# A stream of weights laid out by partition in place of block by block

## Chip, cores and metric

The kernel runs on all 8 cores of one Trainium2 chip, one program with other data on each core. The metric is device time in microseconds (us) of the slowest core. Before the change the median of 2 runs is 514.31 us (514.0 to 514.63).

## What is computed

One hybrid decoder layer over 512 tokens of width 2048, all in float32:

```
h = RMSNorm(x)
[qA,kA,vA,zA, qB,kB,vB,zB, gA,gB] = h @ W_in
yA = MoBA(qA,kA,vA; T5 bias) * silu(zA)      (8 heads x 128)
yB = Retention(qB,kB,vB) * silu(zB)          (8 heads x 128)
x += (sigmoid(gA) * yA@W_A + sigmoid(gB) * yB@W_B) @ W_o
x += sigmoid(RMSNorm(x) @ W_pg) * (p @ W_pp)
out = RMSNorm(x)
```

Each core makes 64 of the 512 output rows. Nothing is exchanged between cores, so each core reads nearly every weight of the layer once, and each is given its own input tensors.

## The kernel before

**The stream.** The host cuts all the weights into 292 blocks of 128 x 1024 float32 (512 KB each) in the order in which the program uses them (`stream_blocks`, `WEIGHTS`, with `W_OF` giving a block's number). They are the input `w_stream`, of shape [292, 128, 1024]: a block is 512 KB of consecutive memory, and its row for partition p is 4 KB of it. Eight blocks of x transposed (`x_t`) and eight of x (`x_n`), of the same size and also consecutive, are mixed into the stream. So 308 blocks of 512 KB, 161.5 MB in all, are read by each core, and a few small loads beside them.

**The queue.** SyncE (SP) issues every one of these loads (L711 to L723), in the order of `QUEUE`, one DMA per block onto one hardware queue. Each block lands in a slot of SBUF of 4 KB per partition. Before it issues, SP waits until the slot's former block has been used (`slot_empty`, L687 to L709), mostly on `step_done`, which TensorE counts up with the last matmul of a step. The slots let the loads run ahead of their use.

**The work.** TensorE goes through a written-out plan (L906 on). The kinds of step that use a block are:

- `keys`: a block of keys' weights, split into a high and a low part by ScalarE and VectorE, against x transposed in three passes (L772 to L774);
- `own`: a block against the core's own 64 rows, as two matmuls side by side on the two halves of TensorE's columns (L782 and L783), after a wait for the block's own semaphore (`raw_wait`, L810);
- `fold` (L844) and `val` (L895): keys' and values' weights of the attention branches.

The last 128 microseconds hold only `own` steps of the branches' outputs (`a0` to `b1`), of `W_o` (`out0`, `out1`) and of the gate (`gate0`, `gate1`), then a short tail: the gate's tanh, the last norm and the store of the result (L754).

Planned times inside the plan (`BLOCK_LONG = 1.57` per block, and others) set the order of steps on the host. The change touches none of them.

Of the kernel before, what the change touches and what calls it, by code (L numbers as in the profile page):

```python
# [307 lines left out]
W_OF = {(e[0],) + e[2:]: w for w, e in enumerate(WEIGHTS)}  # L308
# [127 lines left out]
def hybrid_block(nc, w_stream, x_t, x_n, x_tok, p_own, gains, g_final, rel_bias, c_onehot, c_mask, c_turn, c_turn_own,  # L436
# [45 lines left out]
    turn_sb, _ = place("turn_sb", [P, 2, S])  # L482
    cos_sb, sin_sb = turn_sb[:, 0, :], turn_sb[:, 1, :]
    _, pB_at = place("pB", [P, 2, SEEN[TT]], F32R)

    weights = nc.alloc_sbuf_tensor_at("weights", [P, 2, 4, SEEN[TT]], F32R, offset=k_at)
# [76 lines left out]
    with ExitStack() as ctx:  # L563
# [60 lines left out]
        def raw_of(s):  # L624
            return raw[LANDS[s][0]][:, :]

        def landing(s):
            return raw_landed[LANDS[s][0]], 16 * LANDINGS[s]
# [56 lines left out]
        @block.sync  # L685
        def _(sp):
            def slot_empty(former):  # L687
                if former is None:
                    return
                kind, i = former  # L690
                if kind == "step":
                    sp.wait_ge(step_done, i + 1)
                elif kind == "scores_a":
                    sp.wait_ge(scores_a_done, i + 1)
                elif kind == "ctx":
                    sp.wait_ge(ctx_done, 2 * (i + 1))
                elif kind == "x_rms":
                    sp.wait_ge(x_mean_done, 1)
                elif kind == "unit_turn":
                    sp.wait_ge(unit_turned, i)  # L700
                elif kind == "k_sum":
                    sp.wait_ge(k_rotated, i)
                elif kind == "queries":
                    sp.wait_ge(scores_b_done, PAIRS)
                    sp.wait_ge(step_done, W_OF["fold", KT - 1] + 1)
                else:
                    sp.wait_ge(lo_ready, SPLIT_OF[kind, i] + 1)
                    if kind == "xT":
                        sp.wait_ge(x_squared, i + 1)  # L709

            for e in QUEUE:  # L711
                kind = e[0]
                if kind in BLOCKS:
                    s = e[1]
                    slot_empty(LANDS[s][1])
                    if kind == "xT":
                        src = x_t[e[2]]
                    elif kind == "xn":
                        src = x_n[e[2]]
                    else:  # L720
                        src = w_stream[W_OF[(kind,) + e[2:]]]
                    semaphore, _ = landing(s)
                    sp.dma_start(raw_of(s), src).then_inc(semaphore, 16)  # L723
                elif kind == "load":
                    what = e[1]
                    if what == "gains":
                        sp.dma_start(g_cols[:, :, :], gains).then_inc(gains_landed, 16)
                    elif what == "eyes":
                        sp.dma_start(eyes[:, :], c_eyes).then_inc(eyes_landed, 16)
                        sp.dma_start(halves_sb[:, :], c_halves).then_inc(eyes_landed, 16)  # L730
                    elif what == "x_tok":
                        sp.dma_start(x_row[:, :, :], x_tok).then_inc(row_landed, 16)
                    elif what == "bias":
                        sp.dma_start(rel_sb[:, :], rel_bias).then_inc(bias_in_landed, 16)
                        sp.dma_start(onehot[:, :], c_onehot).then_inc(bias_in_landed, 16)
                        sp.dma_start(mask_row[:, :], c_mask).then_inc(bias_in_landed, 16)
                        sp.dma_start(p_sb[:, :, :], p_own).then_inc(p_landed, 16)
                    elif what == "turn":
                        sp.dma_start(turn_sb[:, :, :], c_turn).then_inc(turn_landed, 16)
                        sp.dma_start(turn_own[:, :, :], c_turn_own).then_inc(turn_landed, 16)  # L740
                    elif what == "gap":
                        sp.dma_start(gap[:, :], c_gap).then_inc(gap_landed, 16)
                    elif what == "bias_table":
                        sp.wait_ge(bias_stored, 16)
                        for head in range(NH):
                            sp.dma_start(table[head * PER:(head + 1) * PER, :],
                                         bass.AP(bias_row, head * REV, [[1, PER], [1, S]])).then_inc(table_landed, 16)
                    elif what == "g_rows":

                        sp.wait_ge(p_a_turned, TT)  # L750
                        sp.dma_start(g_sb[:, :, :].rearrange("p u c -> p (u c)"), g_final).then_inc(rows_landed, 16)
            for u in range(2):
                sp.wait_ge(result_ready, u + 1)
                sp.dma_start(out[:, u, :], x2_g[:, u, :]).then_inc(out_stored, 16)  # L754
            sp.wait_ge(out_stored, 32)
# [677 lines left out]
def own_columns(w):  # L1433

    return w.reshape(P, 4, 2, P).transpose(0, 2, 1, 3).reshape(P, STEP)


def stream_blocks(w_in, w_a, w_b, w_out, w_pg, w_pp):

    at = {name: i * D_A for i, name in enumerate(["q_a", "k_a", "v_a", "z_a", "q_b", "k_b", "v_b", "z_b"])}  # L1440
    at["g_a"], at["g_b"] = 8 * D_A, 8 * D_A + D

    pairs = (np.arange(NH)[:, None] * DH + np.concatenate([np.arange(0, DH, 2), np.arange(1, DH, 2)])[None]).reshape(-1)
    columns = {}
    for name, *_ in UNITS:
        if name in at:
            columns[name] = w_in[:, at[name]:at[name] + D_A]
        else:
            source = {"g_a": w_in[:, at["g_a"]:at["g_a"] + D], "g_b": w_in[:, at["g_b"]:], "ple": w_pp, "a": w_a, "b": w_b,
                      "out": w_out, "gate": w_pg}[name[:-1]]  # L1450
            columns[name] = source[:, int(name[-1]) * STEP:(int(name[-1]) + 1) * STEP]
    columns["q_b"] = columns["q_b"][:, pairs]
    keys_a, keys_b = w_in[:, at["k_a"]:at["k_a"] + D_A], w_in[:, at["k_b"]:at["k_b"] + D_A][:, pairs]
    values = w_in[:, at["v_b"]:at["v_b"] + D_A], w_in[:, at["v_a"]:at["v_a"] + D_A]
    blocks = np.empty((len(WEIGHTS), P, STEP), np.float32)
    for w, e in enumerate(WEIGHTS):
        if e[0] == "own":
            _, _, u, k = e
            blocks[w] = own_columns(columns[UNITS[u][0]][k * P:(k + 1) * P])
        elif e[0] == "keys":  # L1460
            _, _, half, k = e
            part = keys_b[2 * k * P:2 * (k + 1) * P, half * CH:(half + 1) * CH]
            blocks[w] = part.reshape(2, P, CH).transpose(1, 0, 2).reshape(P, STEP)
        elif e[0] == "fold":
            _, _, ft = e
            blocks[w] = keys_a[ft * P:(ft + 1) * P].reshape(P, NH, DH).transpose(2, 1, 0).reshape(P, STEP)
        else:
            _, _, n = e
            blocks[w] = values[n // KT][(n % KT) * P:(n % KT + 1) * P]
    return blocks  # L1470


def to_rows(x):
# [46 lines left out]
```

## Time and profile before

| | |
|---|---|
| median of 2 runs | 514.31 us |
| the profiled execution | 513.25 us |
| its span, slowest core (core 3) | 511.5 us |
| spans of the 8 cores | 509.1 to 511.5 us |
| PE busy | 461.6 us (90%) |
| DVE, ACT, POOL busy | 116.0, 122.0, 11.2 us |
| main DMA queue (q1) | 163.97 MB, packets busy 96.4% of 16 engines' span |
| HBM read | 163.43 MB, 321 GB/s over the span |

The span runs from the first to the last instruction of a core, and the execution's own time is 1.75 us longer. "PE" is TensorE's matmuls, "SPq" the issuing of DMAs by SyncE. The DMA line gives the mean busy share of the core's 16 DMA engines in tenths, and the line GB/s what they moved, in 40 equal slices of 12.8 us.

### The profile page before, as it was taken

The numbers are of one execution on the slowest core, as the hardware profiler recorded it, in microseconds if no ns is written. First come the engines' busy times: TensorE is split into PE (matmuls) and PEld (weight loads), VectorE is DVE, ScalarE is ACT, GpSimd is POOL, SyncE is SP. The second block draws the span as 40 slices with busy tenths as digits, with TensorE's granted clock in tenths as the row PEclk, the third lists the DMA queues.
The fourth block names the chain that finished last, engine by engine and source line by source line (L and its number), as shares of the span: only waits on it lengthen the run. The fifth ranks groups of instructions, "written<-read, shape, count | busy, mean of one in ns | idle before, by whom it ended". The sixth has DMA issues, their size and how long they took to land.

```text
span 511.5 us, 6870 instructions; the slowest of 8 cores (509.1 to 511.5 us)
## 1 busy us (share of the span) xinstructions
PE 461.6 (90%) x2904; PEld 264.9 (52%) x2904; DVE 116.0 (23%) x186; ACT 122.0 (24%) x202; POOL 11.2 (2%) x12
## 2 busy tenths in 40 slices
PE   1998999979999799989999979999998999977763
PEld 0834644526354355546789538888886333311111
DVE  2333362253130101153122560001001111110012
ACT  3423361622110001231112143342223000001012
POOL 0000000007100000000000000000000000000000
PEclk9999999979999899999999999999999999999998
DMA  7999999999999999999999999999999999999991
GB/s 212 337 345 304 336 337 342 312 334 347 324 334 340 320 324 340 343 307 343 337 322 321 345 343 314 338 334 334 323 339 334 322 336 338 334 322 342 335 309 58
DMA packets 46070, 164.43 MB, mean 321 GB/s; under 512 B 5412, under 2 KB 5798, under 8 KB 46040
## 3 DMA queue, kind: packets, MB, share of 16 engines
q1 hardware_dynamic: 46024, 163.97, 96.4%
q8 instruction: 23, 0.38, 0.3%
q14 instruction: 7, 0.06, 0.1%
q10 hardware_dynamic: 16, 0.02, 0.0%
HBM read 163.43 MB, written 0.54 MB: 321 GB/s over the span
## 4 chain that ended last, share of the span: by engine, by line
PE 62%; DMA 29%; SPq 3%; DVE 2%; ACT 2%; issue 1%; ACTq 0%; DVEq 0%
DMA raw<-in_w_stream 29%; PE bank L782 24%; PE bank L772 9%; PE bank L773 9%; PE bank L774 9%; PE bank L895 6%; PE bank L844 3%; SPq L723 2%; PE bank L954 1%; DVE k_rot L1339 1%; DVE k_swap L1336 0%; PE bank L902 0%; PE bank L783 0%; PE bank L960 0%; PE bank L942 0%
## 5 line engine op out<-in xcount | busy, mean ns | idle before, releaser
L782 PE MATMUL bank<-raw,h 128*64 128x512 f32 x256 | 121.4, 610 | 9.2 <-DMA raw<-in_w_stream 9.2
L783 PE MATMUL bank<-raw,h 128*64 128x512 f32 x256 | 121.4, 610 | 0.0
L782 PEld LDWEIGHTS bank<-raw,h 128*64 128x64 f32 x256 | 31.9, 138 | 76.3 <-issue 52.1
L772 PE MATMUL bank<-xT_hi,slot 128*128 128x512 f32 x128 | 53.7, 420 | 12.5 <-DVE slot L1235 12.5
L773 PE MATMUL bank<-xT_lo,slot 128*128 128x512 f32 x128 | 51.7, 404 | 0.0
L774 PE MATMUL bank<-xT_hi,slot 128*128 128x512 f32 x128 | 51.5, 402 | 0.0
L782 PE MATMUL bank<-raw,x_f 128*64 128x512 f32 x64 | 33.8, 614 | 12.7 <-DMA raw<-in_w_stream 12.5
L772 PEld LDWEIGHTS bank<-xT_hi,slot 128*128 128x128 f32 x128 | 25.1, 196 | 28.3 <-issue 23.3
L772 PE MATMUL bank<-weights,xn_hi 128*128 128x512 f32 x96 | 34.9, 363 | 1.0 <-issue 1.0
L1179 ACT ACTIVATE ctx_sb<-bank,g_cols 128x512 f32<-128x512 f32 x32 | 22.0, 688 | 57.0 <-PE bank L774 57.0
L773 PE MATMUL bank<-weights,xn_hi 128*128 128x512 f32 x96 | 34.2, 356 | 0.0
L774 PE MATMUL bank<-weights,xn_lo 128*128 128x512 f32 x96 | 34.0, 354 | 0.0
L783 PE MATMUL bank<-raw,x_f 128*64 128x512 f32 x64 | 33.9, 616 | 0.0
L1235 DVE TENSOR_TENSOR slot<-raw,slot 128x1024 fp32r<-128x1024 f32 x16 | 19.5, 1220 | 55.2 <-ACT slot L1056 54.9
L783 PEld LDWEIGHTS bank<-raw,h 128*64 128x64 f32 x256 | 31.9, 138 | 0.0
L782 PE MATMUL bank<-raw,m_f 128*64 128x512 f32 x64 | 29.1, 598 | 2.2 <-DMA raw<-in_w_stream 2.2
L895 PE MATMUL bank<-raw,ctx_sb 128*64 128x128 f32 x512 | 29.7, 274 | 0.0
L783 PE MATMUL bank<-raw,m_f 128*64 128x512 f32 x64 | 29.1, 598 | 0.0
L895 PEld LDWEIGHTS bank<-raw,ctx_sb 128*64 128x64 f32 x512 | 27.8, 137 | 1.1
L774 PEld LDWEIGHTS bank<-xT_hi,slot 128*128 128x128 f32 x128 | 25.0, 195 | 5.7
L773 PEld LDWEIGHTS bank<-xT_lo,slot 128*128 128x128 f32 x128 | 25.1, 196 | 5.1 <-issue 0.2
L782 PEld LDWEIGHTS bank<-raw,x_f 128*64 128x64 f32 x64 | 6.3, 135 | 38.6 <-DMA raw<-in_w_stream 30.3
(153 smaller groups left out, 542.0 us busy)
## 6 DMA issues: line engine op xcount, KB each, us to landing
raw<-in_w_stream SPq DMA_DIRECT2D x292, 512.0 KB, 18.7
raw<-in_x_t SPq DMA_DIRECT2D x8, 512.0 KB, 15.8
raw<-in_x_n SPq DMA_DIRECT2D x8, 512.0 KB, 18.4
x_row<-in_x_tok SPq DMA_DIRECT2D x1, 512.0 KB, 8.2
turn_sb<-in_c_turn SPq DMA_DIRECT2D x1, 512.0 KB, 15.8
out<-ple SPq DMA_DIRECT2D x2, 256.0 KB, 2.3
gap<-in_c_gap SPq DMA_DIRECT2D x1, 256.0 KB, 18.1
table<-bias_row SPq DMA_DIRECT2D x8, 32.0 KB, 12.4
```

The source lines that it names most:

```text
L723: sp.dma_start(raw_of(s), src).then_inc(semaphore, 16)
L772: pe.matmul(acc, st_hi, mv_hi, start=first, stop=False)
L773: pe.matmul(acc, st_hi, mv_lo, start=False, stop=False)
L774: return pe.matmul(acc, st_lo, mv_hi, start=False, stop=last)
L782: pe.matmul(acc[0:OWN, :], st, left, start=first, stop=last)
L783: return pe.matmul(acc[OWN:P, :], st, right, start=first, stop=last)
L844: mm = pe.matmul(acc[w * OWN:(w + 1) * OWN, head * OWN:(head + 1) * OWN], part[:, head, w, :], q_a[:, head, :], start=head == 0, stop=head ...
L895: mm = pe.matmul(acc[w * OWN:(w + 1) * OWN, i * P:(i + 1) * P], part[:, head * OWN:(head + 1) * OWN], raw_of(s)[:, head * DH:(head + 1) * ...
L954: mm = pe.matmul(score_bank[w * OWN:(w + 1) * OWN, :], q_b[:, 2 * pair + w, :], k_rot[:, (2 * pair + w) % 4, :], start=True, stop=True)
L1179: act.activation(ctx_sb[:, n % CTX_RING, :, :].rearrange("p w (h b t) -> p (w h) b t", h=NH, b=TT) [:, :, 2 * half:2 * half + 2, :], acc[: ...
L1235: dve.tensor_tensor(lo, raw_of(s), hi.bitcast(F32), ALU.subtract).then_inc(lo_ready, 1)
L1339: dve.tensor_tensor(k_rot[:, j, :], k_rot[:, j, :], k_swap[:, j, :], ALU.add).then_inc(k_rotated, 1)
```

## The change

The same 292 blocks are stored as [128, 292, 1024] in place of [292, 128, 1024]. The transposition is done on the host, before the inputs are handed over. Every DMA still moves one block of 128 rows of 4 KB into the same slot, from rows that now lie 292 x 4 KB = 1168 KiB (1,196,032 bytes) apart and were adjacent before. Rows of blocks that follow each other are adjacent within a partition. `x_t` and `x_n` keep their layout.

```diff
-                        src = w_stream[W_OF[(kind,) + e[2:]]]
+                        src = w_stream[:, W_OF[(kind,) + e[2:]], :]
                     semaphore, _ = landing(s)
                     sp.dma_start(raw_of(s), src).then_inc(semaphore, 16)
...
             blocks[w] = values[n // KT][(n % KT) * P:(n % KT + 1) * P]
-    return blocks
+    return np.ascontiguousarray(blocks.transpose(1, 0, 2))
```

## Rows read from the trace of the kernel before

**Rows 1.** Spans and granted TensorE clock of the cores, and the page's first line

```profile
core 1: 509.2 us, clock 0.988
...
core 3: 511.5 us, clock 0.987
...
die 0 (median of its cores): 511.1 us, clock 0.987
die 1 (median of its cores): 511.0 us, clock 0.987
span 511.5 us, 6870 instructions; the slowest of 8 cores (509.1 to 511.5 us)
```

**Rows 2.** The page's DMA lines of core 3, 40 slices, and its main queue

```profile
DMA  7999999999999999999999999999999999999991
GB/s 212 337 345 304 336 337 342 312 334 347 324 334 340 320 324 340 343 307 343 337 322 321 345 343 314 338 334 334 323 339 334 322 336 338 334 322 342 335 309 58
DMA packets 46070, 164.43 MB, mean 321 GB/s; under 512 B 5412, under 2 KB 5798, under 8 KB 46040
q1 hardware_dynamic: 46024, 163.97, 96.4%
```

**Rows 3.** Busy times by stretch: engines, PE clock, DMA share, GB/s

```profile
60.00:220.00 160.00, 152.33 (x647) 76.86 (x646) 40.48 (x52) 41.19 (x60) 10.98 (x8) 0.97 1.00 333
220.00:300.00 80.00, 76.11 (x837) 53.68 (x833) 31.16 (x65) 18.19 (x42) 0.00 (x0) 1.00 0.99 330
300.00:390.00 90.00, 88.80 (x812) 76.31 (x811) 9.04 (x16) 29.36 (x49) 0.00 (x0) 1.00 0.99 331
390.00:445.00 55.00, 53.15 (x257) 18.40 (x251) 7.10 (x11) 5.23 (x14) 0.00 (x0) 1.00 1.00 333
445.00:504.00 59.00, 44.10 (x172) 9.98 (x170) 4.47 (x8) 3.71 (x8) 0.00 (x0) 1.00 0.90 302
504.00:511.50 7.50, 0.62 (x4) 0.45 (x4) 3.11 (x6) 3.10 (x6) 0.00 (x0) 0.80 0.19 70
```

**Rows 4.** The chain of waits from 440 us to the end: start, length, what

```profile
445.21 18.80 DMA raw<-in_w_stream
464.35 18.58 DMA raw<-in_w_stream
...
484.07 18.73 DMA raw<-in_w_stream
502.84 0.64 PE bank L782
...
504.68 1.28 ACT L1116
```

**Rows 5.** Line 723, issues of the stream: ns min/median/max, and landing

```profile
L723 SPq DMA_DIRECT2D raw<-in_w_stream x292: 327/1190/4102, 1.7 to 484.1; - x146
...
DMA to landing us min/median/max: 7.0/18.7/21.6
```

**Rows 6.** The DMA queue's own waits, 60 to 390 us: total us, times, longest

```profile
SPq L723 <- PE bank L783: 61.7, 57, 3.6
SPq L723 <- PE bank L774: 28.6, 15, 7.0
SPq L723 <- PE bank L844: 22.7, 12, 4.1
SPq L723 <- PE bank L895: 15.2, 15, 1.9
```

**Rows 7.** The page's groups of own steps that waited for blocks

```profile
L782 PE MATMUL bank<-raw,h 128*64 128x512 f32 x256 | 121.4, 610 | 9.2 <-DMA raw<-in_w_stream 9.2
...
L782 PE MATMUL bank<-raw,x_f 128*64 128x512 f32 x64 | 33.8, 614 | 12.7 <-DMA raw<-in_w_stream 12.5
...
L782 PE MATMUL bank<-raw,m_f 128*64 128x512 f32 x64 | 29.1, 598 | 2.2 <-DMA raw<-in_w_stream 2.2
```

**Rows 8.** Issues of DMAs on SP in time: start, us, what

```profile
2.12 0.43 SPq L729 DMA_DIRECT2D eyes<-in_c_eyes  x1
...
3.09 0.35 SPq L732 DMA_DIRECT2D x_row<-in_x_tok  x1
...
508.34 0.82 SPq L754 DMA_DIRECT2D out<-ple  x2
```

**Rows 9.** GB/s of core 1, 40 slices of its span

```profile
GB/s 229 342 344 309 336 338 341 300 345 350 308 323 349 331 312 345 342 310 333 346 341 310 342 339 319 327 341 346 308 334 342 329 331 332 343 322 337 330 333 78
```

**Rows 10.** GB/s of core 3 from 200 to 300 us, 40 slices of 2.5 us

```profile
GB/s 364 341 316 356 346 349 347 329 288 282 315 313 329 321 333 377 352 321 333 356 352 329 333 341 347 323 302 287 318 306 293 362 342 359 341 338 344 331 349 341
```

## Prediction

> **What bounds the kernel now.** I read the spans first: the two dies agree to 0.1 us [rows 1], so this is one undisturbed execution. Next the DMA line: the 16 DMA engines are busy in nine tenths or more of each slice from 12.8 to 499 us, at 304 to 347 GB/s [rows 2]. In stretches the share is 0.99 to 1.00 and the rate 330 to 333 GB/s from 60 to 445 us [rows 3]. At that rate a block of 524,288 bytes takes 524,288 / 333,000 = 1.57 us, and the 308 blocks 161.5 MB / 333 GB/s = 485 us. That is the kernel: stream, 485 us; a start before full rate and the small loads, some 18 us; and what follows the last block.
>
> The end of the chain confirms it. The last block is issued at 484.07 and takes 18.73 us to land, at 502.80; one step of TensorE follows, and a tail that ends at 511.5 [rows 4]. So 8.7 us lie behind the stream, and no layout touches them. A landing takes 18.7 us in the median [rows 5], which is 18.7 / 1.57 = 12 blocks in the queue at once. SP itself waits often for a free slot, 128 us in four groups from 60 to 390 us [rows 6], but with 12 blocks in flight behind it these waits leave no DMA engine idle.
>
> TensorE is a close second: busy 152.33 of 160, 76.11 of 80, 88.80 of 90 and 53.15 of 55 us up to 445, then 44.10 of 59 [rows 3]. It is idle for 14.6 us up to 445 and 14.9 us after. Of the waits of own steps, 23.9 us are for blocks [rows 7]. So a slower stream costs its whole loss, and a faster one gives at most the idle time, 29.5 us.
>
> **The change part by part.**
>
> *Number and size of packets.* The queue's packets between 2 and 8 KB are 46,040 - 5,798 = 40,242 [rows 2]; 308 blocks of 128 rows are 39,424. So each 4 KB row is already a packet of its own, although the rows lie adjacent: the destination is 128 partitions. The change keeps 128 rows of 4 KB, so packets, bytes and shares of the engines stay. Cost 0, from both sides: nothing could be merged before, and nothing is split after.
>
> *Issue on SP.* The source gets a row pitch of its own. A stream DMA takes 327 ns at the least, and its median 1190 ns holds waits for room in the queue [rows 5]. The nearest DMA with a row pitch on the memory side is the result's store, 0.82 us for two, 0.41 each, beside 0.35 and 0.43 for loads of consecutive memory [rows 8]. Bounds: -0.02 to +0.1 us per issue, against 1.57 us of transfer per block; taken at 0. It is hidden by the 12 blocks in flight, and would show only beyond 1.57 us, where 308 issues would become the bound.
>
> *Where the reads fall.* This is the only term that can matter. Before, a block's reads lie in one 512 KB piece of memory, and the stream walks through 153 MB. After, the same block is 128 reads of 4 KB over all 153 MB, and the walk advances by 4 KB in each of 128 places. The trace has no strided block, so I bound the rate by what this stream shows. Low: the slices at 304, 312, 307 and 314 GB/s [rows 2], mean 309. High: the slices at 345, 347, 343 and 345, taken together 345. Core 1 dips in the same early slices (309, 300, 308) and rises in the same ones (344, 350) [rows 9], so the rate of this stream isn't constant, and something moves it by 10%. The terms: on the 490 us from 12.8 to 502.8, 309 in place of 333 is 490 x (333 / 309 - 1) = +38 us. On the 432 us from 60 to 492, 345 is 432 x (1 - 333 / 345) = -15 us. I take 0 within these: the row is the unit of a packet in both layouts, and a packet of 4 KB is consecutive in both.
>
> Here a rule speaks against the change. The rate of the consecutive layout is 330 to 333 GB/s in every long stretch [rows 3]. The Trainium skill, page "DMA: Bandwidth & Descriptors", section "Latency and other measured facts", reports copies of 128 rows whose row pitch is a large power of two as slower: 207 GB/s at 512 KiB, 103 at 4 MiB, and 214 again once 4 KiB are added to the latter. Our 1168 KiB is 73 x 16 KiB, no power of two, and so by that rule the rate would stay; as an estimate from its figures, 512 KiB's loss of 3% would be +17 us here, and 4 MiB's would double the time. No run here shows either yet.
>
> *After the stream.* The last step and the tail: 0. The sum of the terms is 0: span 511.5 + 0, execution 513.25 + 0. The median of the runs stands 1.06 us above the profiled execution, so I predict 514 us for the median.
>
> **The rivals.**
>
> *A, forecast: the rate stays.* For: same packets, same bytes, same number of blocks in flight. Against: the dips, which show that the rate can move. Its own range is a rate within 1.5% of 333, 507 to 522 us. Chance 0.52.
>
> *B, slower: scattered rows are read less well.* Memory serves a run of adjacent rows better than rows 1168 KiB apart, and each packet takes longer. For: this is the property that the change removes, and the stream has no slack, so each per cent of rate costs 4.9 us at once. Its price: half-way to the dips, 321 GB/s, is 490 x (333 / 321 - 1) = +18, 532 us; all the way is +38, 552 us. It decides from a rate of 326 GB/s on (2%). What is late next is TensorE in own steps: its waits for blocks [rows 7] grow from 24 us by the loss, and SP's waits for slots [rows 6] shrink. Against: nothing in the trace; a 4 KB packet could be long enough by itself. Chance 0.28.
>
> *C, faster: the reads spread better.* Today the blocks in flight lie in 12 x 512 KB = 6 MB that follow each other, on every core at the same point of its stream; if the dips that cores 3 and 1 share at slices 4 and 8 [rows 2, 9] come from where these pieces lie, then reading 128 places at a time evens them out. At 345 GB/s the stream saves 15 us, and TensorE's 29.5 us of idle time allow it: 499 us. More rate would be worth less, as TensorE is at 95 to 99% up to 390 us [rows 3]: the floor is 511.5 - 29.5 + 2.8 = 485 us. Against: the dips aren't as regular later on (core 3 has 314 at slice 25 where core 1 has 319, but 309 at slice 39 where core 1 has 333), which speaks as much for chance as for places. Chance 0.16.
>
> The Trainium skill, page "HBM Reference", section "Specifications (TRN2)", puts the share of a core at about 358 GB/s when both cores of a pair stream. The trace's 333 is under it; as an estimate, going up to it would be worth 490 x (1 - 333 / 358) = 34 us, more than TensorE lets through.
>
> *D, much slower: a fixed pitch makes the engines collide.* All rows of a block lie at one fixed pitch, so that if the pitch falls on a period of the memory, the engines, which work through their rows side by side, keep hitting one part of it. The lowest rate seen over any 2.5 us is 282 GB/s [rows 10]; a whole stream at that is 490 x (333 / 282 - 1) = +89, 603 us. For: the mechanism needs only a pitch that fits. Against: the pitch has an odd factor of 73. Chance 0.04. By the Trainium skill's rule on pitch (page "DMA: Bandwidth & Descriptors", section "Latency and other measured facts") this case needs a large power of two, which 1168 KiB is not; at its worst figure it would be dearer still.
>
> That the change does nothing to the addresses is excluded: both the host's array and the source of the DMA change.
>
> **How the numbers follow.** A 0.52, B 0.28, C 0.16, D 0.04. A measurement of this kernel tells some 2% (10 us) from no change. Slower by over 2%: B and D, 0.32. Faster by over 2%: C, 0.16. Within: A, 0.52. Predicted: A's 514. The range reaches down to 500, which leaves out about the better half of C, 0.08, and up to 540, between B's two prices, which leaves out D and a third of B, some 0.12.
>
> **What would show each step.** The packets stay at 46,070 and under 8 KB at 46,040, or the first step is wrong. The least issue time of the stream's DMAs stays near 0.33 us, or the second is. The third is the GB/s in the stretches: 333 for A, about 321 or less for B with the landing time above 19 us and more idle time before own steps, 345 for C with dips gone and TensorE busy over 97%, below 290 for D. The tail behind the last landing stays 8.7 us. The forecast is wrong if the rate moves by more than 2% either way; if the rate rises and the time doesn't fall, the step on TensorE's idle time is wrong.

## The result: slower by 0.5%

The changed kernel takes 516.67 us in the median of 9 runs (516.2 to 517.63), the kernel before 514.2 us beside it. The ratio is 1.0054 with a 95% interval of 1.0043 to 1.0065, so the change costs 2.2 to 3.3 us. That is far within the 2% called no change ahead of the prediction, and within its range. But it is clear of the scatter of the runs and has the sign of rival B, where the forecast was no difference: the step "Where the reads fall", which took the new layout's price as 0, was wrong.

In many of the runs further down some cores ran at a lower granted clock (mostly 0.93 to 0.95, on two chips in every run), and there, beside a ratio or in place of it, the cores with a granted clock of 0.98 or more are compared, which are called cores at full clock.

### The profile after

The page's DMA lines of the changed kernel's slowest core, core 2, with 40 slices of 12.9 us:

```profile
span 515.5 us, 6870 instructions; the slowest of 8 cores (512.7 to 515.5 us)
DMA  7999999999999999999999999999999999999991
GB/s 209 327 342 312 334 328 336 327 322 342 295 345 337 319 320 340 338 297 338 338 332 302 347 341 309 335 339 339 308 335 341 311 316 340 344 318 318 344 322 73
DMA packets 46070, 164.43 MB, mean 319 GB/s; under 512 B 5412, under 2 KB 5798, under 8 KB 46040
q1 hardware_dynamic: 46024, 163.97, 96.4%
```

Packets, their sizes and the share of the engines are those of [rows 2] to the last packet. The rate isn't. These are the stretches of the same core, columns as in [rows 3]:

```profile
60.00:220.00 160.00, 150.68 (x644) 75.34 (x644) 40.48 (x52) 41.00 (x60) 10.98 (x8) 0.98 0.99 330
220.00:300.00 80.00, 76.25 (x830) 53.84 (x828) 29.83 (x61) 17.97 (x41) 0.00 (x0) 0.98 0.99 326
300.00:390.00 90.00, 88.80 (x794) 75.44 (x792) 10.36 (x20) 29.05 (x45) 0.00 (x0) 1.00 1.00 330
390.00:445.00 55.00, 53.15 (x268) 19.47 (x266) 6.41 (x10) 5.00 (x14) 0.00 (x0) 0.97 1.00 327
```

With the engines at the same share, 330, 326, 330 and 327 GB/s stand where [rows 3] has 333, 330, 331 and 333: about 1% less. The chain of waits, first, shows that the loss reaches the end. The line of the stream's issues, second, shows that a dearer issue isn't its cause:

```profile
448.85 20.09 DMA raw<-in_w_stream
469.11 37.32 DMA raw<-in_w_stream x2
506.47 0.64 PE bank L782
...
508.31 1.28 ACT L1116
```

```profile
L723 SPq DMA_DIRECT2D raw<-in_w_stream x292: 327/1289/3562, 1.7 to 487.3; - x146
```

The last block lands at 469.11 + 37.32 = 506.43 us, 3.6 us later than the 502.80 of [rows 4]. Behind it lie 9.1 us, beside 8.7. The least issue time is the 327 ns of [rows 5]. So nine tenths of the 4.0 us between the two spans are in the length of the stream. (These two executions lie 4.0 us apart, somewhat more than the medians.)

The records of the single packets say it most sharply. They are shown here in a table of their own: all 39,682 packets of 4 KB of each core, mean over 8 cores (and from core to core), the typical one, the share of those over 250 ns, and the mean of those.

```
                         mean ns              median   over 250 ns   their mean
before                   196.0 (195.6-196.7)  159      12.1%         445 ns
changed                  197.3 (197.0-197.5)  159      14.0%         410 ns
```

Even the core with the longest packets before (196.7 ns) has shorter ones than any core after (197.0 ns at the least). The typical packet takes 159 ns in both, and only the tail has moved: more packets are slow, each of them by less. In the mean it is 197.3 / 196.0 = +0.7%, and 0.7% of the 490 us of stream is some 3.3 us, at the upper edge of what was measured.

### The profile page after: what moved, and what is told of

Same layout as the page of the kernel before. It is cut to its first block, busy times and chain, and to the rows that moved or that the text cites. A ratio compares the mean times of both kernels' runs of the same rounds, so it can differ in the third digit from the quotient of the medians.

```text
span 515.5 us, 6870 instructions; the slowest of 8 cores (512.7 to 515.5 us)
## 1 busy us (share of the span) xinstructions
PE 462.8 (90%) x2904; PEld 264.4 (51%) x2904; DVE 115.9 (22%) x186; ACT 121.9 (24%) x202; POOL 11.2 (2%) x12
## 2 busy tenths in 40 slices
DMA packets 46070, 164.43 MB, mean 319 GB/s; under 512 B 5412, under 2 KB 5798, under 8 KB 46040
## 3 DMA queue, kind: packets, MB, share of 16 engines
q1 hardware_dynamic: 46024, 163.97, 96.4%
## 4 chain that ended last, share of the span: by engine, by line
PE 51%; DMA 42%; SPq 2%; ACT 2%; issue 1%; DVE 1%; ACTq 0%; DVEq 0%
DMA raw<-in_w_stream 42%; PE bank L782 18%; PE bank L772 8%; PE bank L773 7%; PE bank L774 7%; PE bank L895 6%; PE bank L844 2%; SPq L723 2%; PE bank L942 1%; PE bank L902 1%; DVE slot L1235 0%; ACT slot L1056 0%; PE bank L783 0%; PE bank L954 0%; ACT L1116 0%
## 5 line engine op out<-in xcount | busy, mean ns | idle before, releaser
L772 PE MATMUL bank<-xT_hi,slot 128*128 128x512 f32 x128 | 52.8, 412 | 13.2 <-DVE slot L1235 13.2
L774 PE MATMUL bank<-xT_hi,slot 128*128 128x512 f32 x128 | 50.4, 394 | 0.0
L772 PEld LDWEIGHTS bank<-xT_hi,slot 128*128 128x128 f32 x128 | 24.4, 191 | 28.8 <-issue 24.1
L774 PEld LDWEIGHTS bank<-xT_hi,slot 128*128 128x128 f32 x128 | 24.5, 191 | 5.4
## 6 DMA issues: line engine op xcount, KB each, us to landing
raw<-in_w_stream SPq DMA_DIRECT2D x292, 512.0 KB, 18.7
```

The lines of the kernel that those rows point to most:

```text
L772: pe.matmul(acc, st_hi, mv_hi, start=first, stop=False)
L774: return pe.matmul(acc, st_lo, mv_hi, start=False, stop=last)
```

## Experiments

**Theory 1**, adjacency: one DMA engine reads rows of neighbouring partitions one after another (a premise that no run here shows), and a packet is slower where its next row isn't the next 4 KB of memory. Its later form: what counts is how far away the next row is. **Theory 2**: the pitch, 292 x 4 KiB, is a multiple of 16 KiB, so that all rows of a DMA have one place within 16 KiB. **Theory 3**: the more memory the blocks in flight cover, the slower each read. Rival D of the prediction, a pitch that makes the engines collide, is tested beside them.

Most kernels use one edit, which lays the blocks out by partition within groups of GROUP blocks. The pitch is then GROUP x 4 KiB:

```diff
-                        src = w_stream[W_OF[(kind,) + e[2:]]]
+                        w = W_OF[(kind,) + e[2:]]
+                        src = w_stream[w // GROUP, :, w % GROUP, :]
...
-    return blocks
+    groups = -(-len(WEIGHTS) // GROUP)
+    padded = np.zeros((groups * GROUP, P, STEP), np.float32)
+    padded[:len(WEIGHTS)] = blocks
+    return np.ascontiguousarray(padded.reshape(groups, GROUP, P, STEP).transpose(0, 2, 1, 3))
```

### The change again, and three other pitches (one chip)

The changed kernel, no edit:

> The changed kernel once more, unedited, as the measure for the three runs beside it on one chip. All three theories: ratio to the kernel before 1.004 to 1.007, some 2.5 us, as in the result; the DMA engines' share stays 0.99 to 1.00 and the mean rate from 60 to 445 us is 0.5 to 1% below 333 GB/s. If the ratio comes out at 1.000, the result was a matter of the chip and there is nothing to explain.

Measured: 1.0102 (1.0087 to 1.0118), 525.78 us beside 520.27. The loss is real, and its size isn't the same on every chip: on this one both kernels are slower, and the change costs some 5 us. Between cores at full clock it is 5.1 us (table further down).

GROUP = 4:

> Blocks in groups of 4, by partition inside a group: the 128 rows of a block lie 16 KiB apart, in 2 MiB of memory. Theory 1 (adjacency: a packet is slower as soon as its engine's next row isn't the next 4 KB of memory, whatever the distance): ratio 1.005. Theory 2 (the pitch is a multiple of 16 KiB, so that all rows of one DMA have the same place within 16 KiB): 1.005 or more, as 16 KiB itself has this property. Theory 3 (spread: the wider the memory that the blocks in flight cover, the slower): 1.000 to 1.001, since 2 MiB is little more than the 512 KB before.

Measured: 1.0308 (1.0277 to 1.0338). Theory 3 gave no loss here; it is three times that of the changed kernel. The GB/s of its slowest core, core 3:

```profile
GB/s 200 297 329 308 284 342 345 306 325 331 267 285 336 293 320 321 355 319 313 333 318 333 263 268 318 325 311 324 326 338 323 329 329 320 326 327 335 336 315 61
```

The rate isn't lower everywhere. It reaches 342 to 355 in some slices and falls to 263 to 285 in others, deeper than any slice between the first and the last of [rows 2]. The share of packets over 250 ns is even lower than in the changed kernel (11.5%), but they take 521 ns on the mean. That is another picture than the change's: fewer slow packets, and longer ones.

GROUP = 73:

> Groups of 73 blocks: rows of a block 292 KiB apart (73 x 4 KiB, an odd number of rows), over 36.5 MiB. Theory 1 (adjacency): 1.005. Theory 2 (multiple of 16 KiB): 1.000, as the rows of one DMA now take all four places within 16 KiB. Theory 3 (spread): between, 1.002 to 1.004.

Measured: 1.0126 (1.0112 to 1.0140). GROUP = 293, the changed layout with one unused block:

> One unused block added, so that the changed layout's pitch is 293 x 4 KiB = 1172 KiB in place of 1168 KiB; all else as in the changed kernel, and the unused block is never read. Theory 1 (adjacency): 1.005, as the changed kernel. Theory 2 (multiple of 16 KiB): back to 1.000. Theory 3 (spread): 1.005.

Measured: 1.0138 (1.0120 to 1.0155). An odd number of rows doesn't bring the time back: theory 2 is refuted, and 1168 KiB is no worse than its odd neighbours; by the cores at full clock it is even 1.8 us better (table further down). Four times the spread (292 to 1172 KiB) adds nothing clear either.

### Rows apart, blocks apart: two layouts that failed as a test

Sixteen pieces of 8 adjacent rows, far from each other:

```diff
+                        src = w_stream[:, W_OF[(kind,) + e[2:]], :, :]
...
+    return np.ascontiguousarray(blocks.reshape(len(WEIGHTS), 16, 8, STEP).transpose(1, 0, 2, 3))
```

> Half of the change: a block's 128 rows lie in 16 pieces of 8 adjacent rows (32 KB), and the pieces 292 x 32 KB = 9344 KiB apart, the distance that the changed kernel also has between row p and row p + 8. If each of the 16 DMA engines takes 8 neighbouring partitions, every engine again reads 32 KB on end, while the engines are as far apart as in the changed kernel. Theory 1 (adjacency inside an engine's run): back to 1.000. Theory 3 (spread of the blocks in flight over memory): 1.010 to 1.013, as the changed kernel on the chip of the last four runs, or 1.005 as in the result.

The rows of one block permuted within its 512 KB:

```diff
+                        src = w_stream[W_OF[(kind,) + e[2:]]].rearrange("j e n -> e j n")
...
+    return np.ascontiguousarray(blocks.reshape(len(WEIGHTS), 16, 8, STEP).transpose(0, 2, 1, 3))
```

> The other half: a block stays in its own 512 KB, but its rows are permuted so that the 8 rows of neighbouring partitions lie 64 KB apart and partitions 8 apart are adjacent. An engine's successive packets are no longer adjacent; the memory covered is exactly that of the kernel before. Theory 1 (adjacency): slower by as much as the changed kernel on this chip or more, 1.005 to 1.014. Theory 3 (spread): 1.000.

Measured: 650.63 us (627.31 to 672.32; no ratio) and 668.27 us (641.70 to 680.65), both against 524.83. For the second there is a ratio of 1.2288 (1.2232 to 1.2344), from only two of its six runs, its fastest. Neither theory has room for this, and the layouts, which are opposite to each other, hardly explain both. What the two share is a source in three dimensions, and a least issue time of 536 ns. A first control of that form, with every address as before (`blocks.reshape(len(WEIGHTS), 16, 8, STEP)` on the host alone), went with a later group:

> Every address and row order as in the kernel before; only the source of the stream's DMAs is described in three dimensions (16 x 8 x 1024), as in the two runs that came out at 1.23 or more with opposite layouts. If the description alone made those slow: 1.2 or more again, least issue time 0.54 us in place of 0.33, and those two runs say nothing on layout. If it was the layouts: 1.00.

Measured: 530.09 us beside 529.94, and its least issue time was 327 ns, that of the kernel before. Consecutive memory can be folded back into fewer dimensions, and by the issue time it seems to have been, so this didn't test the form. With 4 KB left unused behind each 8 rows it can't fold:

```diff
+                        src = w_stream[W_OF[(kind,) + e[2:]], :, 0:8, :]
...
+    spaced = np.zeros((len(WEIGHTS), 16, 9, STEP), np.float32)
+    spaced[:, :, 0:8] = blocks.reshape(len(WEIGHTS), 16, 8, STEP)
+    return spaced
```

> Rows and order as in the kernel before, with 4 KB left unused after each 8 rows, so that the source keeps three dimensions (16 x 8 rows, the 16 pieces 36 KiB apart) and can't be written in two. If the form made the two runs with 1.23 slow, by another sharing-out of partitions over the engines: 1.2 or more, least issue time 0.54 us, and the typical packet longer, not only the slow ones. If it was their layouts: 1.000 to 1.002.

Measured: 1.2399 (1.2364 to 1.2434), with the rows in nearly the places of the kernel before. Its stream's issues, and a stretch of its slowest core:

```profile
L723 SPq DMA_DIRECT2D raw<-in_w_stream x292: 536/1682/5949, 1.6 to 610.2; - x146
```

```profile
60.00:220.00 160.00, 127.29 (x488) 59.67 (x488) 38.73 (x50) 35.02 (x52) 10.98 (x8) 0.90 1.03 249
```

The least issue is 536 ns, the engines are busy throughout, and they move 249 GB/s where [rows 3] has 333. The median packet takes 213 to 255 ns by core, not 159: here nearly every packet is slower, not a tail. The mean packet is 243 or 244 ns in all three runs of this form, whatever their layout. So it is the form that costs some 24% (the 4 KB left unused can hardly: no pitch in these experiments but powers of two cost over 2%), and the two layouts above say nothing on where the reads fall. The Trainium skill, page "DMA: Bandwidth & Descriptors", section "The descriptor swizzle", says that in a 128-partition transfer each engine writes one port of SBUF. If this form is shared out otherwise, so that several engines meet at one port, that would fit a slowdown of every packet. No run here shows which engine wrote which partition, so that cause is argued and not shown.

### A pitch of 12 KiB, and large powers of two

GROUP = 3:

> Groups of 3 blocks: rows 12 KiB apart, over 1.5 MiB. The same nearness as the 16 KiB pitch that cost 3.1%, but no power of two. Theory 1 (adjacency) with a surcharge of its own for a pitch of a power of two: 1.005 to 1.014. If the 3.1% came from nearness, as such, of rows that aren't adjacent: 1.02 to 1.03. Theory 3 (spread): 1.000.

Measured: 0.9994 (0.9960 to 1.0029). No adjacent rows, and no clear loss. The interval is wide, and the slowest core of a run was often one at a lower clock, in both kernels; the cores at full clock are 0.9 us slower than those of the kernel before (519.6 beside 518.7 us, table further down). That is still far less than the 5.1 us of the changed kernel on its chip. Theory 1 in its first form, the same price at any distance, fails here, and the runs below with both kernels on one chip confirm it.

GROUP = 512:

> The changed layout with the block number's range padded from 292 to 512 (the added blocks are never read): the pitch is 2 MiB, a large power of two. If rows at a pitch of a power of two collide (rival D of the prediction, and theory 1 with the surcharge): clearly slower, 1.03 to 1.5. If only adjacency counts: 1.005 to 1.014. Theory 3 (spread): 1.005 to 1.014.

Measured: 2.6113 (2.5979 to 2.6247), 1367.96 us. And GROUP = 128, with a later group:

> Groups of 128 blocks: rows 512 KiB apart, over 64 MiB. If the loss at a pitch of a power of two grows with the pitch, between 1.031 at 16 KiB and 2.61 at 2 MiB: 1.1 to 2. If only 2 MiB falls on a period of the memory: 1.01 to 1.04. By the spread or distance alone: 1.005 to 1.014.

Measured: 1.1988 (1.1957 to 1.2019). The same stretch of both, 2 MiB first, then 512 KiB:

```profile
60.00:220.00 160.00, 77.61 (x228) 34.96 (x228) 24.52 (x28) 22.85 (x28) 0.00 (x0) 0.65 0.89 127
```

```profile
60.00:220.00 160.00, 130.96 (x515) 65.25 (x515) 38.12 (x48) 35.45 (x51) 10.96 (x8) 0.88 0.97 277
```

At 2 MiB the stream moves 127 GB/s, and TensorE, without blocks, drops from 95% busy to 49%. The median packet still takes 159 ns, but 39% are over 250 ns and take 1032 ns on the mean. So there are pitches that cost what rival D feared, and the 603 us that it was given fell short by far for one of them. That the engines then hit one part of the memory is argued and not shown. The Trainium skill, page "DMA: Bandwidth & Descriptors", section "Latency and other measured facts", has 164 GB/s at a pitch of 2 MiB and 207 at 512 KiB beside 214 at full rate, so, as an estimate, 1.30 and 1.03 in time. This kernel, on all cores at once, shows 2.61 and 1.20: the direction holds, the sizes don't carry over. And 16 KiB, which isn't large, already cost 3.1%.

### Is it the spread of the blocks, or the distance between rows?

Each block whole, the blocks far apart:

```diff
+                        src = w_stream[37 * W_OF[(kind,) + e[2:]] % len(WEIGHTS)]
...
+    placed = np.empty_like(blocks)
+    placed[37 * np.arange(len(WEIGHTS)) % len(WEIGHTS)] = blocks
+    return placed
```

> Each block is 512 KB of consecutive memory as in the kernel before, but block w lies at place 37 x w mod 292, so that blocks that follow each other in the stream are 18.5 MiB apart and the 12 blocks in flight are spread over all 153 MB. Theory 3 (spread of the reads in flight): 1.005 to 1.012, as the changed kernel. Theory 1 in its new form (the distance between rows that one engine reads one after another): 1.000.

Measured: 0.9986 (0.9972 to 1.0001), 514.29 us beside 515.18. The 12 blocks in flight now lie all over 153 MB, and nothing is lost: theory 3 is refuted. Its GB/s, core 5:

```profile
GB/s 214 332 341 321 327 330 343 317 328 348 325 319 322 346 326 318 345 338 321 327 333 338 321 324 346 324 333 331 337 321 333 341 330 327 336 331 326 331 320 63
```

GROUP = 9, in the same group of runs:

> Rows 36 KiB apart (9 x 4 KiB), over 4.5 MiB. If the loss sets in by degrees with the distance: 1.002 to 1.006, between 12 KiB (none) and 76 KiB (all of it). If it has a step somewhere between: 1.000 or as much as the changed kernel, 1.005 to 1.013.

Measured: 1.0033 (1.0019 to 1.0047). Its interval and that of the shuffled blocks are apart: the same packets, on one chip, at other distances. Of its packets 13.3% are over 250 ns, with a mean of 432 ns: in both numbers between before (12.1%, 445) and the change (14.0%, 410).

### The small pitches beside the change

Five more runs were to set pitches beside the changed kernel on one chip each; on both chips part of the cores had a granted clock near 0.93 in every run. The changed kernel, GROUP = 3 and GROUP = 19:

> The changed kernel as the measure for this chip. 1.005 to 1.010 by the two chips so far, by every theory.

> Rows 12 KiB apart again, now beside the changed kernel on one chip; the first look gave 0.9994 with an interval of 0.996 to 1.003. Theory 1 (a packet is slower as soon as the engine's next row isn't adjacent, whatever the distance): the same ratio as the changed kernel beside it. Theory 3 (the loss comes with the width of memory covered): 0.999 to 1.002, clearly under the changed kernel.

> Rows 76 KiB apart (19 x 4 KiB), a block's rows over 9.5 MiB. Theory 3 (spread): between the 12 KiB pitch and the changed kernel, 1.002 to 1.008. Theory 1 (adjacency alone): the same as the changed kernel and as the 12 KiB pitch.

The medians are 529.93, 527.39 and 529.39 us beside 529.94, and say nothing, since the slowest core was one at a lower clock. The spans of the cores at full clock do. Those of the profiled executions: first those with the addresses of the kernel before (the folded control), then 12 KiB, then 76 KiB, then the changed kernel.

```profile
core 0: 510.2 us, clock 0.990
core 1: 510.7 us, clock 0.989
core 2: 511.8 us, clock 0.989
core 3: 511.7 us, clock 0.990
core 4: 510.8 us, clock 0.990
core 5: 511.1 us, clock 0.981
```

```profile
core 0: 511.0 us, clock 0.985
core 1: 511.9 us, clock 0.989
```

```profile
core 4: 514.4 us, clock 0.985
core 5: 514.6 us, clock 0.987
```

```profile
core 4: 514.5 us, clock 0.985
core 5: 514.2 us, clock 0.993
core 6: 515.6 us, clock 0.988
core 7: 513.6 us, clock 0.989
```

12 KiB lies with the old addresses, 76 KiB with the changed kernel. On another chip the pair was run again:

> Rows 12 KiB apart. If the loss comes with the distance between an engine's successive rows (36 KiB cost 1.0033, 1168 KiB 1.005 to 1.010): 0.999 to 1.002. If broken adjacency has a price of its own: at least half of what the changed kernel beside it loses.

> The changed kernel on the same chip as the 12 KiB pitch: 1.005 to 1.010, with some 14% of its 4 KB packets taking over 250 ns where the kernel before has 12%, and each of those shorter on the mean.

Measured: 527.6 and 529.97 us beside 529.63, without a ratio. Cores at full clock of the 12 KiB pitch, then of the changed kernel:

```profile
core 0: 511.0 us, clock 0.991
core 1: 511.2 us, clock 0.981
```

```profile
core 2: 513.1 us, clock 0.990
core 3: 514.7 us, clock 0.985
core 6: 514.3 us, clock 0.986
core 7: 513.2 us, clock 0.992
```

The packets agree: 12.2% over 250 ns for 12 KiB, 14.1% for the change. A few cores of one execution are little to go by, so here are all runs on record: the mean span of the cores with a granted clock of 0.98 or more, and what it is over the kernel before in the same group. By the scatter between runs a difference is good to 0.2 to 0.4 us (one standard error), that of 16 KiB to 0.7 us.

```
before it, median   layout              mean span   cores   over before
520.27 us           before              517.0 us    70
                    1168 KiB, change    522.2 us    30      +5.1 us
                    292 KiB             523.9 us    29      +6.9 us
                    1172 KiB            524.0 us    32      +6.9 us
                    16 KiB              525.6 us    12      +8.5 us
524.83 us           before              518.7 us    69
                    12 KiB              519.6 us    60      +0.9 us
529.94 us           before              510.6 us    34
                    folded control      510.9 us    19      +0.4 us
                    12 KiB              511.3 us    20      +0.7 us
                    76 KiB              514.9 us    19      +4.4 us
                    1168 KiB, change    514.1 us    24      +3.5 us
515.18 us           before              511.6 us    81
                    blocks shuffled     511.3 us    35      -0.3 us
                    36 KiB              513.8 us    44      +2.2 us
529.63 us           before              510.8 us    34
                    12 KiB              511.3 us    17      +0.5 us
                    1168 KiB, change    514.0 us    26      +3.2 us
```

On both chips where the two ran together, 12 KiB costs at most a fifth of what the change costs. It may not be quite free: +0.9, +0.7 and +0.5 us in three groups, 0.1 to 0.2%, within the interval of its ratio, where the folded control, with the addresses of the kernel before, has +0.4. The 16 KiB pitch loses by this table too, though less than by its ratio; few of its cores reached 0.98, and its slower ones didn't.

### What they add up to

```
distance between rows   before, us   ratio (its 95% interval)      over 250 ns   their mean
4 KiB    before                      1                             12.1%         445 ns
12 KiB                  524.83       0.9994 (0.9960 to 1.0029)     12.5%         463 ns
36 KiB                  515.18       1.0033 (1.0019 to 1.0047)     13.3%         432 ns
292 KiB                 520.27       1.0126 (1.0112 to 1.0140)     14.8%         416 ns
1168 KiB the change     514.2        1.0054 (1.0043 to 1.0065)     14.0%         410 ns
1168 KiB again          520.27       1.0102 (1.0087 to 1.0118)     14.9%         411 ns
1172 KiB                520.27       1.0138 (1.0120 to 1.0155)     14.4%         429 ns
16 KiB                  520.27       1.0308 (1.0277 to 1.0338)     11.5%         521 ns
512 KiB                 515.18       1.1988 (1.1957 to 1.2019)     13.9%         629 ns
2 MiB                   524.83       2.6113 (2.5979 to 2.6247)     39.4%         1032 ns
```

Ratios compare strictly only within one value of "before": the change itself cost 0.5% in one group and 1.0% in another. The two columns on packets are of one execution each, and those of the kernel before are of the first comparison alone.

Shown: the loss depends on where the rows of one block lie to each other, not on the distance between blocks. It is a fifth of the change's or less at 12 KiB, partly there at 36 KiB (+2.2 us beside the change's +3.2 and +3.5 on other chips) and full at 76 KiB. Distance isn't all of it, which the theories leave without a reason: on one chip 76 KiB cost 0.8 us more than 1168 KiB, and on another 292 and 1172 KiB cost 1.8 us more. And the three pitches of a power of two are a further, larger loss with another tail. Not shown: what in the memory it is, and whether the distance counts within one engine's rows or over the whole block, since both grow together with a uniform pitch and the two layouts that would part them were masked by their form. I leave that open.

## Why the prediction was right or wrong

**What bounds the kernel: right.** A rate lower by about 1% moved the last landing by 3.6 us in the profiles, and nothing after it gave any of that back; the 8.7 us behind it, which were to stay, came out at 9.1.

**Packets and issue: right.** 46,070 packets, 46,040 under 8 KB, least issue 327 ns, all unchanged.

**Where the reads fall: wrong, and this is the step that failed.** The term was taken as 0 because a 4 KB packet is consecutive in both layouts. It measured +2.8 us (2.2 to 3.3), from packets of 197.3 ns in place of 196.0. The bounds, -15 and +38 us, held, but between them I had nothing to choose by, and 0 was a choice of convenience. The argument that a packet of 4 KB stands for itself is refuted, by the same packets at other distances: 36 KiB (1.0033) against blocks scattered whole (0.9986) in one group, and the changed kernel against 12 KiB on two chips. What the new distance does in the memory stays open. With no slack in the stream a term of either sign was sure to show in a measurement that tells 0.1%, and my 2% of what can be told was far too coarse: the changed kernel's runs lie within 0.3% of each other. (One sum is off by a little: the chance left out above the range is 0.04 + 0.28 / 3 = 0.13, not 0.12.)

**Rival B had the sign and the place, not the size.** It was given 532 to 552 us. What was late next went the way it said, though own steps took up only half of the lost time: their waits for blocks, on the page of the changed kernel,

```profile
L782 PE MATMUL bank<-raw,h 128*64 128x512 f32 x256 | 122.0, 611 | 10.3 <-DMA raw<-in_w_stream 10.3
...
L782 PE MATMUL bank<-raw,x_f 128*64 128x512 f32 x64 | 33.9, 615 | 13.6 <-DMA raw<-in_w_stream 13.5
...
L782 PE MATMUL bank<-raw,m_f 128*64 128x512 f32 x64 | 28.9, 597 | 2.1 <-DMA raw<-in_w_stream 2.1
```

sum to 25.9 us where [rows 7] has 23.9. SP's waits for slots shrank from 128 us [rows 6] to 118. The landing time, which was to pass 19 us, stayed at 18.7 in the median.

**Rival C's ground is refuted.** It rested on the dips of slices 4 and 8 coming from where the blocks lie. Here is core 1 of the changed kernel, to be set beside [rows 9]:

```profile
GB/s 229 336 342 306 330 338 341 296 342 341 316 325 336 330 309 343 338 312 333 337 336 303 342 335 321 324 339 339 307 330 336 331 323 336 333 321 332 328 340 92
```

306 and 296 at slices 4 and 8, 309 at slice 15, 312 at 18, 303 at 22: with every address changed the dips stay where they were (309, 300, 312, 310, 310), and in the shuffled layout too slices 4 and 8 are lower than those beside them. They come from something that recurs with time or with the count of transfers, about every 45 us or 29 blocks (slices 4, 8, 11, 15, 18, 22, 25 and 29; by the packets of all 8 cores, too, the rate is most like itself 45 us later, in both kernels and with the shuffled blocks); what it is wasn't tried.

**Rival D** was rightly unlikely for 1168 KiB. That it needs a large power of two was too narrow: 16 KiB cost 3.1%. Its price was worked out from 282 GB/s as the lowest rate of any 2.5 us, but [rows 10] cover only 200 to 300 us.

## What to carry to other kernels

Where the DMA engines are busy all through, read the length of single packets and not only their number: the same packets at other distances in memory had another tail. Lay a block out so that its rows are close together (12 KiB between them cost 0.3% at the most here), keep the pitch off powers of two (16 KiB, 512 KiB and 2 MiB were dear), and don't count on a layout by partition to help: blocks may lie anywhere, rows of one block may not. And check that a new source pattern keeps the form of the DMA: the least issue time, 0.33 or 0.54 us, tells it at once.

## What was not expected of the hardware

- The pitch can decide everything: 1168 and 1172 KiB cost 1%, 512 KiB 20%, and 2 MiB 161% on all 8 cores at once.
- A source in three dimensions that doesn't fold cost 24% with the same packets and nearly the same addresses: issue 536 ns in place of 327, the median packet 213 to 255 ns in place of 159.
- The typical 4 KB packet took 159 ns in nearly every layout. The layout's price is in the tail, which is 12% of the packets before the change and takes some 445 ns each. Only at 2 MiB were the engines also idle more, busy for 86.6% of the slowest core's span in place of 96.4%.
